# A trunk step on eight cores: the first key slice loaded ahead of the core's own rows

## The chip, the cores and the metric

The kernel runs on all 8 cores of one Trainium2 chip, the same program on each with its own inputs. The metric is device time of the slowest core in microseconds (us). Before the change three runs gave a median of 740.16 us (739.5 to 740.78).

## The reference: what is computed

One layer of a decoder trunk, for a prompt of 512 tokens and 8 sample sequences of 8 tokens, width 2048, in fp32. Cut to what matters here:

```
z = rmsnorm(x, norm1_g) @ w_in              # one projection, split by columns:
bg, cg, xt, q, k, v, o, ig, fg = split(z)   # 3 x 1024 conv, q and k 512, v and o 1024, gates
y_conv = rmsnorm(bg * conv3(cg * xt), conv_out_g)
h = mlstm(q / sqrt(128), k, v, ig, fg)      # 4 heads, matrix memory
x = x + concat(y_conv, sigmoid(o) * rmsnorm(h)) @ w_out
x = x + (silu(rmsnorm(x, norm2_g) @ wg) * (rmsnorm(x, norm2_g) @ wu)) @ wd     # d_ff 5632
y = rmsnorm(x, final_norm_g)
```

Each core owns 64 prompt rows and one sample sequence of 8 rows: 72 own rows, with 2 halo rows for the convolution. Keys are needed of all 512 prompt tokens, so every core computes them all.

## The kernel before

**Weights as a stream.** All weights come as 392 pieces of 128 x 1024 fp32 (512 KB), in the order of the list STREAM; SyncE (SP) issues them one after another into a ring of raw buffers, and waits before an issue until the piece that held the buffer has been used (line 400; the issue itself is line 404). fp32 precision comes from two rounded parts: ScalarE (ACT) copies a raw piece into a rounded high part (line 910, `whi<-raw`), VectorE (DVE) subtracts it and leaves the low part in place (line 1212, `wlo<-raw,whi`). TensorE (PE) then does three matmuls for each of the piece's two k tiles: high times high, high times low, low times high (lines 494 to 496, six matmuls of 512 columns for a piece). ACT and DVE split pieces strictly in stream order: a call `ahead(n)` splits all pieces up to number n, and whatever the program puts between two such calls stands in the same queue.

**The key phase.** Eight steps, one for each key piece `k0` to `k7`. For each of two k tiles a step does a pass of 19 matmuls (`keys_of`): four heads of keys, a block of values, gate sums, and the sample rows (`x8hl`, both parts of the 8 sample rows beside 32 zero columns). The tokens come in four slices of 1 MB (`xr`); a k tile of them is turned by four PE transposes (`turn_tokens`, `tr0` to `tr15`, line 545) into one PSUM bank, bank 0, and leaves it as a rounded high part by ACT (`xThi`, line 956) and a low part by DVE (`xTlo`, line 1254). The next `tr` may be written when `xTlo` has been taken. Between the passes of a step PE does four pieces of the projections of the own rows: q in the first two steps, then c0, x0, b0.

**The own rows.** `xo` (72 + 2 rows) is turned by 16 transposes into three PSUM banks (`xo0` to `xo2`, line 534), scaled by DVE (`xof`, line 1241), rounded by ACT (`xohi`, line 929) and split by DVE (`xolo`, line 1275). Before the change this stands at the very start, and the pieces q0 and q1 come ahead of k0; the sample rows are copied out of `xohi` and `xolo` by GpSimd.

**Order and banks.** Each engine's order is written out by hand. FIRST_USES lists which use takes which of four PSUM banks, in order; the next use of a bank waits until the one before it is freed (`open_use`). STREAM gives the order of the pieces, WITH_KEYS the pieces of the own projections that go with the keys.

**The end.** After the key phase come c1, x1, b1, the memory's scores and values, the output projection (`out`), gate and up projections (`g`, `u`, 11 chunks each), and the down projection (`down0` to `down3`, 22 pieces each). The last gate chunk's hidden values are turned and split inside down0 (`tf10`, `hhi`, `hlo`).

Of the kernel before, what the change touches and what calls it, by code (L numbers as in the profile page):

```python
# [85 lines left out]
EARLY = 2  # L86
STREAM = WITH_KEYS[:EARLY]
for j in range(PIECES):
    STREAM += [("k", j)] + WITH_KEYS[max(j * GROUP, EARLY):(j + 1) * GROUP]
# [16 lines left out]
FIRST_USES = [("xo0", 1), ("xo1", 2), ("xo2", 3), ("tr0", 0), ("tr1", 0)]  # L106
for j in range(PIECES):
    if j < PIECES - 1:
        FIRST_USES += [(f"tr{2 * j + 2}", 0)]
# [4 lines left out]
    FIRST_USES += {2: [("tq", 0)], 5: [("gates8", 0)], 6: [("tu0", 0)], 7: [("tg", 0)]}.get(j, [])  # L114
    FIRST_USES += {1: [("q", 3)], 3: [("c0", 3)], 5: [("x0", 3)], 7: [("b0", 3)]}.get(j, [])
# [30 lines left out]
def trunk(nc):  # L146
# [15 lines left out]
    with ExitStack() as ctx:  # L162
# [14 lines left out]
        xr = place("xr", [P, 4, ST, XQ])  # L177
        yg, gf = place("yg", [T, D], late), place("gf", [1, D], late)
# [82 lines left out]
        cv = place("cv", [P, PER, CW])  # L261
        G = [P, ST + 1, H]
# [123 lines left out]
        x_rest = sem("x_rest")  # L386
# [6 lines left out]
        def _(sp):  # L393
# [12 lines left out]
            sp.dma_start(xo[0:T, :], x_own).then_inc(xo_in, 16)  # L406
            sp.dma_start(xo[T:TH, :], x_slots[OWN0 - HALO:OWN0, :]).then_inc(halo_in, 16)
# [9 lines left out]
            for n in range(len(STREAM)):  # L417
                if n == 1:
                    sp.dma_start(xr[:, 0, :, 0:XQ // 2], by_tile[:, :, 0:XQ // 2]).then_inc(x_in[0], 16)
                if STREAM[n][0] == "k" and STREAM[n][1] in (2, 4, 6):  # L420
                    load_tokens(STREAM[n][1] // 2)
                    load_values(STREAM[n][1] // 2)
# [14 lines left out]
        def _(pool):  # L437
# [5 lines left out]
            pool.memset(x8hl[:, :, 0:K8].bitcast(F32), 0.0)  # L443
# [3 lines left out]
            pool.tensor_copy(x8hl[:, :, K8:K8 + TS], xohi[:, :, S8].bitcast(F32))  # L447
            pool.tensor_copy(x8hl[:, :, K8 + TS:], xolo[:, :, S8].bitcast(F32)).then_inc(x8_ok, 1)
# [19 lines left out]
        def _(pe):  # L468
# [68 lines left out]
            def turn_tokens(k):  # L537
# [3 lines left out]
                if k == 2:  # L541
                    pe.wait_ge(x_rest, 16)
# [5 lines left out]
            def keys_of(k):  # L548
# [26 lines left out]
                if k == 0:  # L575
                    pe.wait_ge(x8_ok, 1)
# [38 lines left out]

            pe.wait_ge(warm_ok, 1)
            for _ in range(3):
                pe.matmul(bank("xo0")[0:T, :], junk[:, 0:T], junk[:, 0:N], start=True, stop=True)
            pe.wait_ge(ident_in, 16)
            pe.wait_ge(xo_in, 16)  # L620
            pe.wait_ge(halo_in, 16)
# [6 lines left out]
            open_use("GK")  # L628
            turn_tokens(1)

            def between_keys(j):

                def piece(i):
                    chunk, n = WITH_KEYS[j * GROUP + i]
                    if j * GROUP + i >= EARLY:
                        (own if chunk in ("q", "b0") else with_halo)(chunk, (n,))

                piece(0)
                if j < PIECES - 1:
                    turn_tokens(2 * j + 3)  # L640
                piece(1)
# [7 lines left out]
                piece(2)  # L649
                if j == 2:  # L650
# [12 lines left out]
                piece(3)  # L663

            for j in range(PIECES):
                keys_of(2 * j)
                if j < PIECES - 1:
                    turn_tokens(2 * j + 2)
                keys_of(2 * j + 1)
# [204 lines left out]
            for f in range(FCH):  # L874
                open_use(f"g{f}")
                project(f"g{f}", [(bank(f"g{f}")[0:T, :], x2_hi, x2_lo, every)], normed if f == 0 else None)
                if f:
                    hidden(f - 1)
                open_use(f"u{f}")
# [8 lines left out]
            for n in range(CH):  # L888
                if n == 1:
                    pe.wait_ge(gf_in, 16)  # L890
                    for i in range(CH):
# [915 lines left out]
```

## Time and profile before

| what | value |
| --- | --- |
| median of three runs | 740.16 us |
| the profiled execution's own time | 745.27 us |
| its span (core 1, the slowest; others 736.0 to 743.7 us) | 743.7 us |
| PE busy | 696.1 us (94%) |
| DVE busy | 565.5 us (76%) |
| ACT busy | 476.8 us (64%) |
| HBM read | 212.71 MB |
| the weights' DMA queue | 87.9% of 16 engines' span |
| line 1212, low parts, 392 | 464.1 us, 1221 ns each |
| line 910, high parts, 392 | 401.6 us, 1055 ns each |

The page's busy shares are averages over a key phase and a long stream of weights, which have different limits. Matmul times are modelled: a matmul of 512 columns is shown with 390 ns, and the next one starts 230 ns after it at the full clock, so the distances of starts are read here, not the durations. The granted clock (PEclk) is given as a share: 1.00 is the level of 2.4 GHz, 0.50 that of 1.2 GHz. The profiled execution lies some 5 us above the median.

### The profile page before, as it was taken

How to read it: one execution, taken by the hardware profiler on the slowest of the kernel's cores; microseconds unless marked ns; L12 is line 12 of the kernel's file. 1: busy time of each engine (PE TensorE's matmuls, PEld its weight loads, DVE VectorE, ACT ScalarE, POOL GpSimd, SP SyncE). 2: the span in 40 equal slices, each digit the busy share in tenths (PEclk: the TensorE clock that was granted, in tenths of full speed). 3: DMA queues.
4: the chain of work that ended last, by engine and by line, in shares of the span. 5: the costliest groups of instructions: out<-in, count | busy, mean ns of one | idle time of the engine just before them, and what ended most of it. 6: DMA issues, size and time to landing. Idle time of an engine off the chain costs nothing.

```text
span 743.7 us, 11866 instructions; the slowest of 8 cores (736.0 to 743.7 us)
## 1 busy us (share of the span) xinstructions
PE 696.1 (94%) x3212; PEld 447.1 (60%) x3212; DVE 565.5 (76%) x672; ACT 476.8 (64%) x558; POOL 37.3 (5%) x81
## 2 busy tenths in 40 slices
PE   5899999989999999998999999889899869999985
PEld 2577777646788876555666666545555436566553
DVE  2585454687968787988999878788888778877784
ACT  2475544773554766778877777677766767666663
POOL 0007200000012300000000000000000000000000
PEclk7999999999999999999999999999999989999998
DMA  8979662685997899999999999999999999999991
GB/s 228 321 224 304 197 187 60 204 275 170 285 335 233 272 329 345 291 319 332 317 341 328 326 338 320 338 324 329 340 318 334 331 328 337 321 335 332 329 318 46
DMA packets 62861, 214.69 MB, mean 289 GB/s; under 512 B 6878, under 2 KB 10334, under 8 KB 62723
## 3 DMA queue, kind: packets, MB, share of 16 engines
q1 hardware_dynamic: 61626, 212.06, 87.9%
q10 hardware_dynamic: 1172, 1.88, 0.9%
q8 instruction: 29, 0.48, 0.3%
q14 instruction: 34, 0.28, 0.1%
HBM read 212.71 MB, written 1.20 MB: 288 GB/s over the span
## 4 chain that ended last, share of the span: by engine, by line
PE 58%; SPq 15%; DMA 11%; DVE 6%; issue 5%; ACT 3%; ACTq 0%; DVEq 0%
SPq L404 15%; PE ps L494 13%; PE ps L495 12%; PE ps L496 12%; DMA raw<-w_ffn 8%; PE ps L469 4%; DVE wlo L1212 3%; DMA raw<-w_down 3%; PE ps L560 3%; PE ps L562 2%; PE ps L561 2%; ACT whi L910 2%; PE ps L545 1%; PE ps L775 1%; PE ps L777 1%
## 5 line engine op out<-in xcount | busy, mean ns | idle before, releaser
L1212 DVE TENSOR_TENSOR wlo<-raw,whi 128x1024 fp32r<-128x1024 f32 x392 | 464.1, 1221 | 96.8 <-ACT whi L910 87.5
L910 ACT ACTIVATE whi<-raw 128x1024 fp32r<-128x1024 f32 x392 | 401.6, 1055 | 126.1 <-DMA raw<-w_ffn 51.9
L494 PE MATMUL ps<-whi,xn2hi 128*72 128x512 f32 x352 | 139.7, 397 | 12.9 <-DVE wlo L1212 12.4
L495 PE MATMUL ps<-whi,xn2lo 128*72 128x512 f32 x352 | 138.5, 394 | 0.0
L496 PE MATMUL ps<-wlo,xn2hi 128*72 128x512 f32 x352 | 138.5, 393 | 0.0
L494 PEld LDWEIGHTS ps<-whi,xn2hi 128*72 128x72 f32 x352 | 49.8, 141 | 55.7 <-issue 28.5
L494 PE MATMUL ps<-whi,hhi 128*72 128x512 f32 x176 | 71.3, 405 | 10.5 <-DVE wlo L1212 10.4
L495 PE MATMUL ps<-whi,hlo 128*72 128x512 f32 x176 | 70.8, 402 | 0.0
L496 PE MATMUL ps<-wlo,hhi 128*72 128x512 f32 x176 | 70.6, 401 | 0.0
L494 PE MATMUL ps<-whi,xohi 128*72 128x512 f32 (+1 forms) x144 | 59.2, 411 | 10.4 <-DVE wlo L1212 10.3
L496 PEld LDWEIGHTS ps<-wlo,xn2hi 128*72 128x72 f32 x352 | 49.7, 141 | 31.6
L495 PEld LDWEIGHTS ps<-whi,xn2lo 128*72 128x72 f32 x352 | 49.8, 141 | 27.0
L495 PE MATMUL ps<-whi,xolo 128*72 128x512 f32 (+1 forms) x144 | 57.5, 400 | 0.0
L496 PE MATMUL ps<-wlo,xohi 128*72 128x512 f32 (+1 forms) x144 | 57.5, 399 | 0.0
L494 PEld LDWEIGHTS ps<-whi,hhi 128*72 128x72 f32 x176 | 25.5, 145 | 30.1 <-issue 15.8
L496 PEld LDWEIGHTS ps<-wlo,hhi 128*72 128x72 f32 x176 | 25.5, 145 | 16.6 <-issue 1.3
L495 PEld LDWEIGHTS ps<-whi,hlo 128*72 128x72 f32 x176 | 25.6, 146 | 15.5 <-issue 1.1
L494 PEld LDWEIGHTS ps<-whi,xohi 128*72 128x72 f32 (+1 forms) x144 | 20.8, 144 | 23.3 <-issue 13.6
L956 ACT ACTIVATE xThi<-ps,vecs_s 128x512 fp32r<-128x512 f32 x16 | 11.0, 687 | 31.6 <-PE ps L545 31.6
L496 PEld LDWEIGHTS ps<-wlo,xohi 128*72 128x72 f32 (+1 forms) x144 | 20.8, 145 | 13.2 <-issue 0.8
L469 PE MATMUL ps<-sm,xr 128*128 128x256 f32 x128 | 28.8, 379 | 0.0
L495 PEld LDWEIGHTS ps<-whi,xolo 128*72 128x72 f32 (+1 forms) x144 | 20.9, 145 | 9.8 <-issue 0.4
(326 smaller groups left out, 718.5 us busy)
## 6 DMA issues: line engine op xcount, KB each, us to landing
raw<-w_ffn SPq DMA_DIRECT2D x176, 512.0 KB, 19.0
raw<-w_down SPq DMA_DIRECT2D x88, 512.0 KB, 19.2
raw<-w_mix SPq DMA_DIRECT2D x48, 512.0 KB, 9.9
raw<-w_conv SPq DMA_DIRECT2D x48, 512.0 KB, 5.7
raw<-w_out SPq DMA_DIRECT2D x32, 512.0 KB, 8.9
xr<-x_slots SPq DMA_DIRECT2D x3, 1024.0 KB, 12.4
vraw<-w_kvg SPq DMA_DIRECT2D x4, 272.0 KB, 13.0
xr<-x_slots SPq DMA_DIRECT2D x2, 512.0 KB, 12.5
```

Source lines behind the costliest of these rows:

```text
L404: sp.dma_start(raws[at_of[n]][:].rearrange("p k c -> p (k c)"), arrays[chunk][j]).then_inc(w_in[n % FLIGHT], 16)
L469: mm = lambda out, w, x, k, n: pe.matmul(out, w, x, start=k == 0, stop=k == n - 1)
L494: pe.matmul(out, hi(k), whi[:, kk, c], start=k == 0, stop=False)
L495: pe.matmul(out, lo(k), whi[:, kk, c], start=False, stop=False)
L496: ins = pe.matmul(out, hi(k), wlo[:, kk, c], start=False, stop=k == last)
L545: ins = pe.transpose(bank(f"tr{k}")[:, t * P:(t + 1) * P], xr[:, k // 4, t, (k % 4) * P:(k % 4 + 1) * P], ident)
L560: pe.matmul(out, hi, xhi, start=k == 0, stop=False)
L561: pe.matmul(out, hi, xlo, start=False, stop=False)
L562: return pe.matmul(out, lo, xhi, start=False, stop=last)
L910: act.activation(hi_of[piece][:], raws[at_of[piece]][:], ACT.Copy).then_inc(hi_ok, 1)
L956: act.activation(xThi[:, k % 2], src, ACT.Copy, scale=V["g1"][:, k:k + 1]).then_inc(xThi_ok, 1)
L1212: tt(los[j][:], raws[j][:], hi_of[piece][:].bitcast(F32), ALU.subtract).then_inc(lo_ok, 1)
```

## The change

The stream now begins with k0 and k1, with no piece of the own projections in the first step; the eight steps take 0, 4, 4, 8, 4, 4, 4 and 4 pieces. The 8 sample rows are loaded apart (`xs`, 64 KB), turned first, and split straight into `x8hl` by ACT and DVE. The first token slice is loaded whole behind k0; the own rows are loaded behind k1, and turned in the first two steps: block 0 and 1 in step 0, block 2 in step 1. All three use PSUM bank 3, and so does q behind them. PE gets five warming matmuls on `junk` instead of three, and two more behind the first two token transposes.

```
-EARLY = 2
-STREAM = WITH_KEYS[:EARLY]
+IN_STEP, at = [], 0
+for count in (0, 4, 4, 8, 4, 4, 4, 4):
+    IN_STEP.append(WITH_KEYS[at:at + count])
+    at += count
...
-FIRST_USES = [("xo0", 1), ("xo1", 2), ("xo2", 3), ("tr0", 0), ("tr1", 0)]
+FIRST_USES = [("xs", 1), ("tr0", 0), ("tr1", 3)]
...
-            sp.dma_start(xo[0:T, :], x_own).then_inc(xo_in, 16)
-            sp.dma_start(xo[T:TH, :], x_slots[OWN0 - HALO:OWN0, :]).then_inc(halo_in, 16)
+            sp.dma_start(xs[:], x_sample).then_inc(xs_in, 16)
...
                 if n == SLOT_OF["k", 0]:
+                    load_tokens(0)
                     load_values(0)
-                    sp.dma_start(xr[:, 0, :, XQ // 2:], by_tile[:, :, XQ // 2:XQ]).then_inc(x_rest, 16)
+                if n == SLOT_OF["k", 1]:
+                    sp.dma_start(xo[0:T, :], x_own).then_inc(xo_in, 16)
+                    sp.dma_start(xo[T:TH, :], x_slots[OWN0 - HALO:OWN0, :]).then_inc(halo_in, 16)
...
-            for b in range(3):
-                turn_own(b)
-            own("q", (0,))
+            pe.wait_ge(xs_in, 16)
+            for k in range(KT):
+                ins = pe.transpose(bank("xs")[:, k * TS:(k + 1) * TS], xs[:, k * P:(k + 1) * P], ident[0:TS, 0:TS])
+            ins.then_inc(use_ready, 1)
             turn_tokens(0)
-            own("q", (1,))
+            turn_tokens(1)
+            warm(2)
```

The work in the later steps moves with the pieces (q's copy and its transposes, the squares of the own rows and their mean one step later). Ahead of the down projection, ACT splits down0's pieces up to 6 before the last hidden values and up to 12 before a table load (before: up to 3), DVE two pieces before the last product `hc` and up to 5 before `hlo`; the four matmuls that spread `final_norm_g` (`gf`) move from down1 into the last four gate chunks. One split (b0's last piece plus 7) moves ahead of the gates' cumulative terms.

DVE's queue in the key phase, from the end of the small constants (`stack`) to the fifth token tile. Before:

```order
L1269 MEMSET stack 48x72
L1270 TENSOR_TENSOR stack<-consts_s 16x8 [waits step]
L1346 TENSOR_TENSOR mso<-sso 74x1 [waits sqo_ok]
L1231 TENSOR_SCALAR mso<-mso 74x1 [waits step]
L1232 RECIPROCAL mso<-mso 74x1 [waits step]
L1212 TENSOR_TENSOR wlo_185<-raw_184,whi_194 128x1024 [waits hi_ok]
L1212 TENSOR_TENSOR wlo_187<-raw_186,whi_195 128x1024 [waits hi_ok]
L1248 TENSOR_TENSOR ghl<-vraw,ghl 128x4x8 [waits vhi_ok]
L1249 TENSOR_TENSOR vlo<-vraw,vhi 128x4x128
L1212 TENSOR_TENSOR wlo_189<-raw_188,whi_196 128x1024 [waits hi_ok]
L1212 TENSOR_TENSOR wlo_191<-raw_190,whi_171 128x1024 [waits hi_ok]
L1254 SCALAR_TENSOR_TENSOR xTlo<-ps,vecs_s,xThi 128x512 [waits use_ready,xThi_ok]
```

The same place now (the first two rows are again the constants' end):

```order
L1296 MEMSET stack 48x72
L1297 TENSOR_TENSOR stack<-consts_s 16x8 [waits step]
L1229 TENSOR_TENSOR wlo_178<-raw_177,whi_172 128x1024 [waits hi_ok]
L1229 TENSOR_TENSOR wlo_180<-raw_179,whi_173 128x1024 [waits hi_ok]
L1275 TENSOR_TENSOR ghl<-vraw,ghl 128x4x8 [waits vhi_ok]
L1276 TENSOR_TENSOR vlo<-vraw,vhi 128x4x128
L1229 TENSOR_TENSOR wlo_182<-raw_181,whi_174 128x1024 [waits hi_ok]
L1229 TENSOR_TENSOR wlo_184<-raw_183,whi_171 128x1024 [waits hi_ok]
L1281 SCALAR_TENSOR_TENSOR xTlo<-ps,vecs_s,xThi 128x512 [waits use_ready,xThi_ok]
L1267 TENSOR_TENSOR xof<-ps,vecs_s 128x296 [waits xTlo_ok,use_ready]
L1302 TENSOR_TENSOR xolo<-xof,xohi 128x296 [waits xof_ok,xohi_ok]
```

The three small operations on `mso` have moved on, and the last block of the own rows (`xof`, `xolo`) now stands behind the fifth token tile, which itself still comes behind the same splits and constants.

PE's queue at the end of the fourth key pass, before (`whi_173` is the high part of piece q4, which follows the pass at once):

```order
L581 MATMUL ps<-xTlo,ghl 16x512
L585 MATMUL ps<-whi_172,x8hl 48x512
L586 MATMUL ps<-wlo_179,x8hl 48x512
L494 MATMUL ps<-whi_173,xohi 72x512 [waits hi_ok,lo_ok]
L495 MATMUL ps<-whi_173,xolo 72x512
L496 MATMUL ps<-wlo_181,xohi 72x512
```

The same place now (`whi_196` and `wlo_201` are the parts of q0; use_free3 says that PSUM bank 3 has been read out):

```order
L584 MATMUL ps<-xTlo,ghl 16x512
L588 MATMUL ps<-whi_195,x8hl 48x512
L589 MATMUL ps<-wlo_199,x8hl 48x512
L499 MATMUL ps<-whi_196,xohi 72x512 [waits use_free3,hi_ok,lo_ok,xohi_ok,xolo_ok]
L500 MATMUL ps<-whi_196,xolo 72x512
L501 MATMUL ps<-wlo_201,xohi 72x512
```

The first piece of q now stands here, and the wait for bank 3 with it; its holder ahead of q is the third block of the own rows, which DVE frees behind the rows shown above.

PE's queue at the start of the program, before:

```order
L618 MATMUL ps<-junk 72x512 [waits warm_ok]
L618 MATMUL ps<-junk 72x512 x2
L534 MATMUL ps<-consts_s,xo 128x74 [waits ident_in,xo_in,halo_in]
L534 MATMUL ps<-consts_s,xo 128x74 x15
L494 MATMUL ps<-whi_170,xohi 72x512 [waits use_free3,hi_ok,lo_ok,xohi_ok,xolo_ok]
```

and now (L548 are the transposes `tr0` and `tr1`, L563 the first matmul of the first key pass):

```order
L621 MATMUL ps<-junk 72x512 [waits warm_ok]
L621 MATMUL ps<-junk 72x512 x4
L628 MATMUL ps<-consts_s,xs 128x8 [waits ident_in,xs_in]
L628 MATMUL ps<-consts_s,xs 128x8 x15
L548 MATMUL ps<-consts_s,xr 128x128 [waits x_in0]
L548 MATMUL ps<-consts_s,xr 128x128 x7
L621 MATMUL ps<-junk 72x512 x2
L563 MATMUL ps<-xThi,whi_171 128x512 [waits use_free1,xTlo_ok,hi_ok,lo_ok]
```

Key pass 0 no longer has q0, q1 and the 16 transposes of the own rows ahead of it.

## Rows read from the trace of the kernel before

**Rows 1.** Busy time of each engine, clock and DMA by stretch, core 1.

```profile
core 1: us, PE busy (x) PEld busy (x) DVE busy (x) ACT busy (x) POOL busy (x), PEclk, DMA share, GB/s
...
45.00:150.00 105.00, 105.00 (x511) 73.87 (x510) 59.26 (x84) 56.89 (x77) 18.38 (x8) 1.00 0.61 190
...
200.00:260.00 60.00, 60.00 (x355) 50.70 (x355) 43.95 (x64) 34.31 (x45) 16.35 (x56) 1.00 0.87 282
260.00:712.00 452.00, 427.60 (x1874) 256.92 (x1873) 378.17 (x368) 320.32 (x356) 1.16 (x8) 0.99 1.00 328
```

**Rows 2.** SP's waits in 40 to 150, 260 to 420, 560 to 743 us.

```profile
SPq L400 <- PE ps L586: 68.1, 7, 15.5
...
SPq L400 <- PE ps L496: 42.7, 38, 4.4
...
SPq L431 <- ACT yg L1198: 26.4, 1, 26.4
```

**Rows 3.** Timeline of PE to its first key pass: start, us, instruction [idle, releaser].

```profile
1.92 4.29 PE L618 MATMUL ps<-junk 128*72 128x512 f32 x6 [1.92 <-DVE junk L1235]
...
8.81 2.21 PE L534 MATMUL ps<-consts_s,xo 74*128 74x74 f32 x16 [2.60 <-DMA consts_s<-consts]
...
22.14 0.67 PE L494 MATMUL ps<-whi,xohi 128*72 128x512 f32 x1 [3.27 <-DVE wlo L1212]
...
24.74 0.96 PE L545 MATMUL ps<-consts_s,xr 128*128 128x128 f32 x4
25.45 0.49 PE L560 MATMUL ps<-xThi,whi 128*128 128x512 f32 x1
```

**Rows 4.** First token load: SP's issue, and the issue table (us to landing).

```profile
2.29 0.53 SPq L419 DMA_DIRECT2D xr<-x_slots  x1
...
xr<-x_slots SPq DMA_DIRECT2D x1, 512.0 KB, 10.8
```

**Rows 5.** Stretches of the start, columns as in rows 1.

```profile
0.00:10.00 10.00, 5.49 (x16) 2.40 (x17) 0.66 (x3) 1.49 (x2) 0.94 (x7) 0.92 0.68 192
...
22.00:24.00 2.00, 1.86 (x5) 1.14 (x6) 1.83 (x3) 0.18 (x1) 0.00 (x0) 0.51 1.01 352
```

**Rows 6.** Timeline of PE from pass 0's end to tr5.

```profile
29.95 0.60 PE L545 MATMUL ps<-consts_s,xr 128*128 128x128 f32 x4
30.30 0.48 PE L560 MATMUL ps<-xThi,whi 128*128 128x512 f32 x1
...
34.79 0.60 PE L545 MATMUL ps<-consts_s,xr 128*128 128x128 f32 x4
...
47.22 0.39 PE L494 MATMUL ps<-whi,xohi 128*72 128x512 f32 x1
...
48.61 0.60 PE L545 MATMUL ps<-consts_s,xr 128*128 128x128 f32 x4
```

**Rows 7.** Timeline of DVE between the fourth and fifth token tiles.

```profile
36.34 0.75 DVE L1254 SCALAR_TENSOR_TENSOR xTlo<-ps,vecs_s,xThi 128x512 fp32r<-128x512 f32 x1 [2.61 <-ACT xThi L956]
37.35 2.36 DVE L1212 TENSOR_TENSOR wlo<-raw,whi 128x1024 fp32r<-128x1024 f32 x2 [0.27 <-ACT whi L910]
...
41.64 0.16 DVE L1346 TENSOR_TENSOR mso<-sso 74x1 f32<-74x1 f32 x1
...
42.26 2.36 DVE L1212 TENSOR_TENSOR wlo<-raw,whi 128x1024 fp32r<-128x1024 f32 x2
...
47.51 0.74 DVE L1254 SCALAR_TENSOR_TENSOR xTlo<-ps,vecs_s,xThi 128x512 fp32r<-128x512 f32 x1
```

**Rows 8.** Timeline of the own rows' blocks on DVE and ACT.

```profile
10.77 0.62 DVE L1241 TENSOR_TENSOR xof<-ps,vecs_s 128x444 f32<-128x444 f32 x1 [0.26 <-PE ps L534]
11.48 0.57 ACT L929 ACTIVATE xohi<-xof 128x444 fp32r<-128x444 f32 x1 [0.31 <-DVE xof L1241]
11.65 0.47 DVE L1241 TENSOR_TENSOR xof<-ps,vecs_s 128x296 f32<-128x296 f32 x1 [0.27 <-DVE xof L1241]
```

**Rows 9.** Timeline of PE: first matmul after two waits in the down projection.

```profile
597.25 0.42 PE L494 MATMUL ps<-whi,hhi 128*72 128x512 f32 x1 [3.62 <-DVE wlo L1212]
...
711.56 0.67 PE L494 MATMUL ps<-whi,hhi 128*72 128x512 f32 x1 [2.17 <-DVE wlo L1212]
```

More of the change, by code:

```diff
@@ L648, in between_keys @@
                     ins.then_inc(use_ready, 1)
-                piece(2)
-                if j == 2:
+                pieces(2, 3)
+                if j == 3:
                     pe.wait_ge(qtok_ok, 1)
@@ L662, in between_keys @@
                     ins.then_inc(use_ready, 1)
-                piece(3)
+                pieces(3, None)
             for j in range(PIECES):
@@ L878, in _ @@
                     hidden(f - 1)
+                if f >= FCH - CH:
+                    pe.wait_ge(gf_in, 16)
+                    open_wide("gf", f - (FCH - CH))
+                    pe.matmul(wide("gf", f - (FCH - CH))[0:T, :], ones[0:1, 0:T], gf[:, (f - (FCH - CH)) * N:(f - (FCH - CH) + 1) * N],
+                              start=True, stop=True).then_inc(wide_ready, 1)
                 open_use(f"u{f}")
@@ L888, in _ @@
             for n in range(CH):
-                if n == 1:
-                    pe.wait_ge(gf_in, 16)
-                    for i in range(CH):
-                        open_wide("gf", i)
-                        pe.matmul(wide("gf", i)[0:T, :], ones[0:1, 0:T], gf[:, i * N:(i + 1) * N], start=True,
-                                  stop=True).then_inc(wide_ready, 1)
                 open_use(f"down{n}")
@@ L925, in _, with own_high @@
             act.activation(spare[:, 0:1], spare[:, 2:3], ACT.Sqrt)
-            for b in range(3):
-                act.wait_ge(xof_ok, b + 1)
+            act.wait_ge(xof_ok, 1)
+            act.activation(x8hl[:, :, K8:K8 + TS], xsf, ACT.Copy).then_inc(x8_ok, 1)
+            def own_high(b):
+                act.wait_ge(xof_ok, b + 2)
                 k = slice(b * XB, min((b + 1) * XB, KT))
@@ L1181, in _ @@
                 ahead(LAST[f"u{f}"] + (AHEAD if f < FCH - 1 else 0))
-            ahead(SLOT_OF["down0", 3])
+            ahead(SLOT_OF["down0", 6])
             hidden_high(FCH - 1)
+            ahead(SLOT_OF["down0", 12])
             act.activation(spare[:, 3:4], r2[:], ACT.Sqrt)
@@ L1235, in _, with own_float @@
             dve.memset(junk[:, 0:N], 0.0).then_inc(warm_ok, 1)
+            dve.memset(x8hl[:, :, 0:K8].bitcast(F32), 0.0)
             dve.wait_ge(vec_in, 16)
-            for b in range(3):
+            src, free = use("xs")
+            tt(xsf, src[:, 0:KT * TS].rearrange("p (k s) -> p k s", s=TS),
+               V["g1"].unsqueeze(2).to_broadcast([P, KT, TS]), ALU.mult).then_inc(xof_ok, 1)
+            dve.wait_ge(xof_ok, 1)
+            dve.sem_inc(free, 1)
+            dve.wait_ge(x8_ok, 1)
+            tt(x8hl[:, :, K8 + TS:], xsf, x8hl[:, :, K8:K8 + TS].bitcast(F32), ALU.subtract).then_inc(x8_ok, 1)
+            def own_float(b):
                 src, free = use(f"xo{b}")
@@ L1660, in _ @@
                 dve.sem_inc(up_free, 1)
-            ahead(SLOT_OF["down0", 3])
+            ahead(SLOT_OF["down0", 5])
             hidden_low(FCH - 1)
```

107 lines of the change are left out of this document (60 added, 47 removed).

## The prediction, made before the result was known

> **What bounds the kernel now.** I read the stretches first, then SP's waits, then the timelines of the first 50 us. The stretches show two regimes [rows 1]. From 45 to 150 us PE has no gap (105 of 105 us) and the DMA engines are busy 61% of the time, so PE sets the pace and the transfers wait for it. From 260 to 712 us the DMA share is 1.00 at 328 GB/s, and PE, DVE and ACT all have time left. SP's waits say the same [rows 2]: in 40 to 150 us SP waits 68.1 us for buffers that key passes (line 586) hold; in 260 to 420 us still 42.7 us, in short pieces; in 560 to 743 us for no buffer at all, only for the output at the very end. So the end is given by how early the stream of weights becomes continuous, and that by how early PE gets through the key phase. A us that PE gains or loses before 260 us should arrive at the end in full. One that it gains in the down projection should not arrive, for the transfers there neither stop nor wait.
>
> **The end's edits: nothing.** PE waits 3.62 us ahead of 597.25 us in the down projection [rows 9], and the additional splits should take such waits away. But SP waits for no buffer there, and PE then waits for weights sooner instead. The four `gf` matmuls move between stretches of the same kind. The split that moves ahead of the gates' cumulative terms is one split, half of 2.36 us [rows 7], early in place of late; I count nothing, and 1.2 us to either side.
>
> **The start.** Before, the first key pass begins at 25.45 us [rows 3]. Now its time, T0, follows from the first token slice. Its first half was issued at 2.29 us and landed 10.8 us later, at 13.1 us [rows 4]. Ahead of it, itself included, stood 576 + 16 + 512 + 512 KB from SP and 112 KB of constants, 1728 KB; now, with the whole slice of 1024 KB, 64 + 512 + 1024 + 112 = 1712 KB. I take 13.1 us again. tr0 and tr1 at 0.71 us each (24.74 to 25.45 [rows 3]) make 1.4; the two warming matmuls are four of the passes of which six take 4.29 us [rows 3], so 2.9. T0 = 17.4 us. Splitting the sample rows ends earlier, since they are turned from about 8.8 us on, when the identity matrix is there, as the own rows were [rows 3]. GpSimd's copies of the sample rows go, and its memset is DVE's now, in a time in which DVE waits for the first data: nothing.
>
> Bounds: at the rate of the first 10 us, 192 GB/s [rows 5], 1.75 MB have moved by 9.1 us, and T0 can't be below 9.1 + 1.4 + 2.9 = 13.4; if the slice, being twice as long, lands 2 us later, T0 is 19.4.
>
> That row also decides about order. When the half slice landed at 13.1 us, more than the 1.77 MB up to it had moved, for at 192 GB/s these take 9.2 us: later transfers share the engines. The Trainium skill (page "DMA: Bandwidth & Descriptors", section "Queues, rings and completion order") states that completion isn't first in, first out for the DMAs of one issuing engine; the trace agrees, by those 3.9 us. By strict order the forecast below would be some 4 us lower, by the rule it stands.
>
> **What the early start runs into.** A key pass takes 4.49 us (30.30 to 34.79), a token transpose 0.35 (29.95 to 30.30), a piece 1.39 (47.22 to 48.61) [rows 6]. In step 0 there are now no pieces. Count from the start of tr3, S. PE goes through tr3 0.35, own block 1 at about 0.5, pass 2, tr4 0.35, own block 2 at 0.35, pass 3: it reaches q0 at S + 10.5. But q0 needs PSUM bank 3, which the third own block held, and DVE reads that out behind a long queue. Before, xTlo of tr3 ended 2.30 us after tr3 began (37.09 against 34.79), and from there to xTlo of tr4 DVE had 10.42 us of work (37.09 to 47.51 [rows 7]): six splits, constants, a value slice and `mso`. Now the same six splits stand there, and more. Block 1 comes ahead: xof 0.62, xohi on ACT 0.57 [rows 8] with 0.1 for each handing over, and then q0's high part on ACT (half of the 2.36 for two, estimated), which puts the first split 2.3 us later than before. `mso` goes (41.64 to 42.26, 0.62). Behind xTlo of tr4 (0.74) comes xof of block 2 (0.47 [rows 8]), with 0.2 for two handings over. So bank 3 is free at S + 2.3 + 10.42 + 2.3 - 0.62 + 0.74 + 0.47 + 0.2 = S + 15.8. PE waits 5.3 us for it. A queue that before came out just in time (xTlo of tr4 ends at 48.25, tr5 starts at 48.61 [rows 6, 7]) is now late.
>
> **The sum.** Compare at tr5. Before, it begins 13.82 us after tr3 (34.79 to 48.61), with q0 to q4 done. Now it begins at S + 15.8 + 1.39 = S + 17.2 with q0 alone done; the four other pieces are 5.56 us of PE work still to come, so it stands as S + 22.75. The new order is level with the old if S = 34.79 - 8.93 = 25.86. S is T0 plus two passes, one transpose and own block 0 (0.5): T0 + 9.83. Level means T0 = 16.0; with 17.4 the key phase is 1.4 us late. From there on DVE and ACT have time again (59 and 57 of 105 us [rows 1]), and PE runs without gaps as before.
>
> To that comes the clock. After a wait of 3.27 us PE started at 22.14 us at the lower level, 1.2 GHz (PEclk 0.51 in 22 to 24 us [rows 3, 5]) and was at the full one from 25.45: 3.3 us in which 1.5 us of work are lost (a distance of 0.43 instead of 0.23 us between matmuls). After 3.62 us it kept the full clock at 597.25, after 2.17 us at 711.56 it didn't (0.42 and 0.67 us for one matmul [rows 9]). For a wait of 5.3 us I take half of 1.5, so 0.75. Sum: + 1.4 + 0.75 = + 2.15 us. On the profiled execution that is 745.27 + 2.15 = 747.4; it lies 5.1 us above the median, which becomes 740.16 + 2.15 = 742.3.
>
> **Rivals.** *The wall doesn't stand* (faster): if DVE gets through its queue so that bank 3 is free when PE comes, at S + 10.5, every 5.3 us is won: level would be T0 = 21.3, and 17.4 gives - 3.9 us, 736.3. For it speaks that DVE is busy little more than half of the key phase; against it that all of its rows there stand ahead of the freeing, and the rows before show no gap in them. It decides from the point at which the wait at q0 is under 1.4 us. Chance 0.17.
>
> *The tokens land early* (the same): the slice lands at 11 us, T0 is near 15.3, and the wall takes it back: - 0.7 + 0.75, 740.2. Rows of 2 KB instead of 1 KB in the token load may help; the sharing of engines speaks against. Chance 0.2.
>
> *The down projection's waits do count*: PE's last wait there (2.17 us and 1.5 at the lower clock [rows 9]) goes, - 2 beside + 2.15: 740.3. Against it stands that the wait at 711.56 is behind down2's result, which the change leaves where it is. Chance 0.08.
>
> *The whole slice lands late*: T0 19.4, + 3.4 and the whole 1.5 for the clock: 745.1. Chance 0.1. The forecast has 0.45.
>
> **Numbers.** Predicted 742.3; the forecast's own range, with T0 from 16 to 18.5 and the clock's loss from 0 to 1.5, is 740.2 to 744.2. About 0.2% (1.5 us) can be told from no change. The forecast lies mostly above that, the two middle rivals within it, so: faster 0.19, same 0.29, slower 0.52. The range reaches from 736.0, the wall's rival, to 745.5.
>
> **What would show it.** In the profile after: the first key pass at 16 to 18.5 us, not 25.45. A wait of PE of 4 to 6 us at q0 (the line of `whi,xohi`), released by DVE's `xof`, at about 38 to 43 us, and PEclk below 1.00 right behind it. No buffer waits of SP in the down projection, and no wait ahead of down0's pieces. If the wait at q0 is absent, the wall's rival has won, and the end comes some 4 us earlier; if the wait is there and the end is earlier all the same, the passing on of delays to the end is wrong.

## The result, and the profile after

The changed kernel takes 760.28 us (median of four runs, 758.39 to 762.21), the kernel before beside it 740.47: a ratio of 1.027, interval 1.0239 to 1.030. Forecast were 742.3 us, and 736.0 to 745.5 as the range. The sign was right, the size missed by 18 us. The experiments ran on four chips, with the kernel before beside them on each; 18 of those runs, nine of them of the kernel before, in which a pair or half a chip ran at a mean clock of 0.80 to 0.90, are left out of all counts, and the ratios of the experiments leave out the runs with a fall (defined below) too, while a time in us beside a ratio is the median of all runs.

The stretches of the profiled execution (core 7, 762.21 us, span 760.6) show where the time is. They answer [rows 1, 5]; the last three columns are PEclk, DMA share and GB/s:

```profile
0.00:10.00 10.00, 7.13 (x26) 2.84 (x26) 1.38 (x5) 1.96 (x4) 0.47 (x6) 1.00 0.77 197
...
20.00:36.00 16.00, 15.36 (x84) 11.58 (x81) 9.00 (x19) 8.93 (x13) 0.00 (x0) 1.00 1.00 335
36.00:40.00 4.00, 0.32 (x2) 0.00 (x0) 4.00 (x6) 0.51 (x1) 0.00 (x0) 0.89 0.96 328
40.00:44.00 4.00, 1.44 (x4) 0.90 (x5) 2.60 (x5) 1.40 (x2) 0.00 (x0) 0.50 0.27 105
46.00:50.00 4.00, 4.00 (x20) 2.50 (x19) 1.15 (x4) 3.59 (x6) 0.00 (x0) 1.00 0.74 193
52.00:60.00 8.00, 8.00 (x34) 5.99 (x33) 3.73 (x4) 1.77 (x3) 0.00 (x0) 0.81 0.30 115
100.00:150.00 50.00, 50.00 (x223) 36.08 (x222) 21.15 (x33) 20.52 (x27) 0.00 (x0) 0.79 0.41 126
200.00:210.00 10.00, 10.00 (x54) 7.56 (x54) 8.08 (x19) 7.76 (x9) 0.00 (x0) 0.81 0.43 138
220.00:260.00 40.00, 40.00 (x240) 34.36 (x239) 30.34 (x46) 19.77 (x28) 9.77 (x40) 1.00 0.88 293
260.00:712.00 452.00, 433.08 (x1941) 267.07 (x1939) 379.45 (x374) 324.50 (x361) 7.20 (x24) 1.00 0.99 326
```

Two things stand out. The forecast's wait is there: PE idle in 36 to 44 us, and the clock at its lower level, 0.50, behind it. And there is something that the forecast doesn't have: from 51 us to about 211 us the granted clock is 0.79 to 0.81, between the two levels, while PE is busy nearly all the time (39.01 of 40 us in 60 to 100 us, 50.00 of 50 in 100 to 150 us). Before, it was 1.00 from 45 to 150 us and from 200 to 260 us [rows 1]. The instruction counts show what it costs: 223 matmuls in 100 to 150 us, where the same work at the full clock makes 254 (a run of the changed kernel without it, below). All eight cores of this execution have it: 0.79 to 0.81 in 52 to 60 and in 100 to 140 us, and a mean clock of 0.941 to 0.947. Of the other three executions no trace was kept, but their mean clocks are 0.943 to 0.950, except on one pair: in the fourth, cores 4 and 5 have 0.986 and 0.990 and end at 745.4 and 737.3 us, the six others at 753.1 to 759.4 us.

The start and the wait, on PE, answering [rows 3, 6]:

```profile
10.93 1.07 PE L548 MATMUL ps<-consts_s,xr 128*128 128x128 f32 x8 [1.90 <-DMA xr<-x_slots]
11.83 3.58 PE L621 MATMUL ps<-junk 128*72 128x512 f32 x4
14.43 1.21 PE L563 MATMUL ps<-xThi,whi 128*128 128x512 f32 x1
...
20.86 0.57 PE L539 MATMUL ps<-consts_s,xo 74*128 74x74 f32 x6 [0.64 <-DMA xo<-x_own]
...
25.76 0.60 PE L548 MATMUL ps<-consts_s,xr 128*128 128x128 f32 x4
...
42.56 0.67 PE L499 MATMUL ps<-whi,xohi 128*72 128x512 f32 x1 [6.24 <-ACT xohi L941]
...
45.16 1.01 PE L548 MATMUL ps<-consts_s,xr 128*128 128x128 f32 x4
45.87 0.53 PE L499 MATMUL ps<-whi,xohi 128*72 128x512 f32 x1
```

The first key pass begins at 14.43 us, 11 us earlier than before; then PE stands for 6.24 us in front of q0, and tr5 (the transpose at 45.16) begins 3.45 us earlier than before, with q0 alone done instead of q0 to q4. The chain that ends the wait, on DVE and ACT, answering [rows 7, 8]: xTlo of tr4, the third own block, its high part. DVE frees bank 3 at 41.88 us; what PE waits for last is the high part on ACT, to 42.42 us.

```profile
40.41 0.74 DVE L1281 SCALAR_TENSOR_TENSOR xTlo<-ps,vecs_s,xThi 128x512 fp32r<-128x512 f32 x1
41.41 0.47 DVE L1267 TENSOR_TENSOR xof<-ps,vecs_s 128x296 f32<-128x296 f32 x1 [0.26 <-DVE xTlo L1281]
```

```profile
41.97 0.45 ACT L941 ACTIVATE xohi<-xof 128x296 fp32r<-128x296 f32 x1 [5.46 <-DVE xof L1267]
```

Last, SP, answering [rows 2, 4]: one group of issues in the timeline that is 35.57 us long, since SP stands in it behind buffers, then the third slice of tokens and that of values (`vraw`), which is queued behind; and SP's waits in 40 to 150 us and at the end.

```profile
25.57 35.57 SPq L410 DMA_DIRECT2D raw<-w_conv  x8
61.19 0.43 SPq L417 DMA_DIRECT2D xr<-x_slots  x1
61.66 0.50 SPq L420 DMA_DIRECT2D vraw<-w_kvg  x1
```

```profile
SPq L406 <- PE ps L589: 58.5, 5, 19.1
SPq L406 <- PE ps L501: 36.0, 24, 8.7
...
SPq L439 <- ACT yg L1215: 25.8, 1, 25.8
```

Behind 560 us SP again waits for nothing but the output. So the time is lost ahead of 260 us, as the forecast said it would have to be; the question is what else happened there.

### The profile page after: what moved, and what is told of

It reads as the page before. It is cut to its first block, busy times and chain, and to the rows that moved or that the text cites. A ratio compares the mean times of both kernels' runs of the same rounds, so it can differ in the third digit from the quotient of the medians.

```text
span 760.6 us, 11917 instructions; the slowest of 8 cores (752.8 to 760.6 us)
## 1 busy us (share of the span) xinstructions
PE 718.9 (95%) x3236; PEld 463.3 (61%) x3236; DVE 567.6 (75%) x675; ACT 477.9 (63%) x559; POOL 37.5 (5%) x78
## 4 chain that ended last, share of the span: by engine, by line
PE 48%; DMA 26%; SPq 11%; issue 5%; ACT 4%; DVE 4%; ACTq 0%; DVEq 0%
DMA raw<-w_ffn 15%; SPq L410 11%; PE ps L499 10%; PE ps L500 10%; PE ps L501 10%; DMA raw<-w_down 7%; PE ps L474 4%; ACT whi L919 3%; DVE wlo L1229 2%; DMA xo<-x_own 2%; PE ps L563 2%; PE ps L564 2%; PE ps L565 2%; DMA vraw<-w_kvg 2%; PE ps L785 1%
## 5 line engine op out<-in xcount | busy, mean ns | idle before, releaser
L499 PE MATMUL ps<-whi,xohi 128*72 128x512 f32 (+1 forms) x144 | 63.0, 437 | 6.3 <-ACT xohi L941 6.2
L500 PE MATMUL ps<-whi,xolo 128*72 128x512 f32 (+1 forms) x144 | 61.3, 426 | 0.0
L501 PE MATMUL ps<-wlo,xohi 128*72 128x512 f32 (+1 forms) x144 | 61.3, 425 | 0.0
L499 PEld LDWEIGHTS ps<-whi,xohi 128*72 128x72 f32 (+1 forms) x144 | 22.8, 158 | 20.1 <-issue 9.5
L501 PEld LDWEIGHTS ps<-wlo,xohi 128*72 128x72 f32 (+1 forms) x144 | 22.7, 158 | 14.2 <-issue 0.7
L967 ACT ACTIVATE xThi<-ps,vecs_s 128x512 fp32r<-128x512 f32 x16 | 10.9, 686 | 30.3 <-PE ps L548 30.3
L500 PEld LDWEIGHTS ps<-whi,xolo 128*72 128x72 f32 (+1 forms) x144 | 22.9, 159 | 10.8 <-issue 0.4
L563 PE MATMUL ps<-xThi,whi 128*128 128x512 f32 x64 | 28.8, 450 | 0.0
```

The lines of the kernel that those rows point to most:

```text
L499: pe.matmul(out, hi(k), whi[:, kk, c], start=k == 0, stop=False)
L500: pe.matmul(out, lo(k), whi[:, kk, c], start=False, stop=False)
L501: ins = pe.matmul(out, hi(k), wlo[:, kk, c], start=False, stop=k == last)
L563: pe.matmul(out, hi, xhi, start=k == 0, stop=False)
L967: act.activation(xThi[:, k % 2], src, ACT.Copy, scale=V["g1"][:, k:k + 1]).then_inc(xThi_ok, 1)
```

## The experiments

Three theories stood at first: that the wait at q0, with its stop and restart, brings on the 0.81 (A); that the earlier, denser run of key passes does (B); that it belongs to the chip or the hour (D). Further letters are explained where they come in. A run counts below as one with a fall (of the granted clock to 0.81) if the slower core of a pair (0 and 1, 2 and 3, ...) ends 9 us or more behind the earliest pair at a mean clock under 0.965.

**No wait at q0 (e1, e10).** In step 1, VectorE and ScalarE take tile 4 and the third own block ahead of the other work instead of behind it (the lines that take them out of the old place are left out here); the constants come one step later.

```
 VectorE, at the head of step j:          ScalarE, likewise:
+    if j == 1:                           +    if j == 1:
+        ahead(first + 2)                 +        ahead(first + 2)
+        turned_low(4)                    +        turned_high(4)
+        own_float(2); own_low(2)         +        own_high(2)
-    if j == 0:                     (ahead of small_constants())
+    if j == 1:
```

> The changed kernel with VectorE and ScalarE reordered only: turned token parts of tile 4, the own rows' third block and their halves come ahead of the splits of q2 and q3, the first values and the next key slice, and the small constants one step later, so that bank 3 is free at about 36 us and TensorE does not wait 6.24 us at q0. Theory A (the wait at q0, with its stop and restart, brings on the granted clock of 0.81 from 51 to 211 us): no 0.81 after 50 us, granted clock 1.00 in 50:200, time 735 to 739 us. Rival B (the denser, earlier run of key passes brings it on, wait or no wait): 0.81 from about 45 to 51 us on, time 752 to 757 us, which is the changed kernel's 760 less the wait.

> The changed kernel with VectorE and ScalarE reordered so that TensorE does not wait at q0, a second time. Theory E: 0.992 to 0.997 of the kernel before in runs without a fall, cores of a pair 5 to 7 us apart, and still runs in which a pair falls to 0.81 from about 20 us on, at about 1.015. Rival A (the fall belongs to the wait at q0): no run with a pair at a mean clock of 0.94 to 0.96.

Measured: 0.9945 of the kernel before (0.9928 to 0.9962; 745.6 against 749.8 us, on a chip on which all kernels are 1% slower) and 0.9939 (0.9915 to 0.9962; 738.9 against 742.4). The wait is gone. What comes next shows on the slowest core of e10:

```profile
34.80 0.39 PE L499 MATMUL ps<-whi,xohi 128*72 128x512 f32 x1
...
70.30 0.63 PE L548 MATMUL ps<-consts_s,xr 128*128 128x128 f32 x4 [3.51 <-DVEq L1289]
```

```profile
64.78 0.23 ACT L960 ACTIVATE ghl<-vraw 128x32 fp32r<-128x32 f32 x1 [5.79 <-DMA vraw<-w_kvg]
```

```profile
51.11 0.50 SPq L420 DMA_DIRECT2D vraw<-w_kvg  x1
```

```profile
48.00:52.00 4.00, 4.00 (x21) 2.67 (x20) 2.61 (x4) 1.06 (x1) 0.00 (x0) 1.00 0.25 40
```

Above are PE, ACT, SP and one stretch. q0 starts without idle time. But at 70 us PE loses 3.51 us: ACT had waited 5.79 us for the third values slice, and DVE and the turned tile behind it came late (that this is the reason is tested in e11). The slice was issued only at 51.11 us, behind weights that waited for buffers, while the DMA engines were nearly idle (share 0.25 in 48 to 52 us). And in 3 of e10's 11 runs one pair of cores still fell to a mean clock of 0.94 to 0.95, at 750 to 753 us: theory A in its simple form is out.

**Zeros in place of the wait (e2, e6).**

```
+    if j == 1:
+        for _ in range(7):
+            pe.matmul(bank("GK")[0:48, :], junk[:, 0:48], junk[:, 0:N], start=False, stop=False)
     pieces(0, 1)
```

> The changed kernel with seven multiplications by zeros (48 rows, 512 columns, added to the gate sums as zeros) on TensorE in front of q0, where it waits 6.24 us; the wait ends when it did, but TensorE works through most of it. Theory A (the idle stretch of TensorE and the restart bring on the 0.81): no half clock behind q0, no 0.81, 740 to 743 us. Rival B (the early dense passes): 0.81 as before from about 51 us, 757 to 762 us. Rival C (what counts is the load that stops and comes back, and zeros are no load): 0.81 though TensorE is kept busy and the clock stays at full level at q0, 757 to 762 us.

> The changed kernel with seven multiplications by zeros in front of q0, a second time, now several runs: Theory A2 (TensorE that stands for 6 us and starts again brings it on): no run with 0.81 at 51 to 212 us, 750 to 753 us. Rival C (what matters is the load that stops, zeros are none): runs with 0.81, at 766 us or more, beside runs without.

Measured: 752.58 against 749.76 us in one run, then 1.0046 (1.0026 to 1.0066); 2 of 10 runs had a pair fallen, at 758 to 759 us. PE doesn't stop at q0 and the clock stays at its full level there (stretches of e6's slowest core):

```profile
36.00:40.00 4.00, 4.00 (x10) 1.11 (x9) 4.00 (x6) 0.00 (x0) 0.00 (x0) 1.00 0.86 326
40.00:46.00 6.00, 5.89 (x25) 3.03 (x24) 3.52 (x5) 3.12 (x5) 0.00 (x0) 1.00 0.31 109
```

The stop, then, isn't needed for a fall, though no trace shows where in the two runs it began. Whether the load that pauses matters (rival C) these runs don't tell.

**The wait in the kernel before (e3, e8).** GpSimd fills a buffer, rewritten later, five times from the end of tile 4 on, and PE waits for it in front of q2.

```
+    pool.wait_ge(use_ready, USE["tr4"] + 1)
+    for n in range(5):
+        pool.memset(suffix[:]...[:, 0:2048], 0.0).then_inc(hold, 1); pool.wait_ge(hold, n + 1)
     ...
+    if j == 1: pe.wait_ge(hold, 5)
     piece(0)
```

> The kernel before with one wait added: TensorE waits in front of q2, where it arrives at about 47.2 us, for GpSimd, which fills a buffer (rewritten later) five times from the end of the turned tile 4 at about 43 us on, some 10 us. Theory A (a stop of about 6 us at this place brings on the 0.81): the granted clock falls to 0.81 within 10 us behind the wait and stays there for some 150 us; 764 to 770 us. Rival B (the early dense passes are the cause, which this kernel does not have): clock 1.00 in 60:200, time 740 + about 6 of wait + 0.8 of clock = 746 to 749 us.

> The kernel before with the added wait of 5.6 us in front of q2, now several runs: Theory A2 (a wait alone does not bring on the 0.81 without the early key passes): all runs 755 to 759 us, 5.6 us of wait and some 2 us of half clock over the kernel before, clock 1.00 in 60:200. Rival A (the wait alone does, in some runs): runs at 770 us or more.

Measured: 757.98 against 749.76 us, then 1.0105 (1.0077 to 1.0132), 749.9 against 741.4; no run of the eight had a fall. PE and the stretches behind its wait (e3):

```profile
52.94 0.67 PE L499 MATMUL ps<-whi,xohi 128*72 128x512 f32 x1 [5.60 <-POOL suffix L452]
```

```profile
52.00:56.00 4.00, 3.06 (x9) 1.94 (x10) 0.00 (x0) 0.00 (x0) 0.57 (x1) 0.50 0.00 0
56.00:60.00 4.00, 4.00 (x19) 2.62 (x18) 0.90 (x2) 1.53 (x3) 0.00 (x0) 0.96 0.41 133
60.00:100.00 40.00, 40.00 (x187) 28.70 (x186) 21.95 (x22) 22.70 (x31) 18.19 (x8) 1.00 0.77 237
```

A wait of 5.60 us in the key phase costs 8.2 to 8.5 us at the end: the wait, the half clock behind it (until some 56.3 us, 3.3 us at nearly twice the distance between matmuls, so about 1.5 us), and 1 us more. The delay arrives in full, as the forecast assumed, and in these eight runs a restart alone didn't bring on the 0.81. That is weaker than it looks: on e3's chip no run of any kernel had a fall, and beside e8's seven runs the changed kernel and its variants on that chip had one in 7 of 24.

**The end's edits alone, in the kernel before (e4).** The edits behind the key phase as in the change's diff: the four broadcasts of `gf` moved into the last up projections, and

```
 ScalarE:  -    ahead(SLOT_OF["down0", 3])             +    ahead(SLOT_OF["down0", 6])   and, behind hidden_high, 12
 VectorE:  -    (AHEAD if f < FCH - 1 else 0)          +    (AHEAD if f < FCH - 1 else 2)
           -    ahead(SLOT_OF["down0", 3])             +    ahead(SLOT_OF["down0", 5])
                                                       +    ahead(LAST["b0"] + 7)
```

> The kernel before with the change's edits behind the key phase alone: two more splits of weights ahead of the last hidden part and of the last gate, three more on ScalarE ahead of the square root's table, seven ahead of the gate sums' small operations, and the four broadcasts of the norm's gains moved ahead into the last up projections. Theory A, the forecast's step (they lie under the weight stream, which is continuous to 712 us): 739.5 to 740.8 us, no difference over 0.2%. Rival (the waits ahead of the down projection, 3.6 and 2.2 us, count): 736 to 739 us, faster by 0.2 to 0.5%.

Measured: 1.0002 (0.999 to 1.0014), 749.5 against 749.8 us. Nothing, as forecast.

**The changed kernel on four further occasions (e5, e9, e16, e18), without an edit.**

> The changed kernel again, on the chip of the first four experiments, where the kernel before takes 749.8 us instead of 740.5. Theory A2 (the long stretch at the clock of 0.81 belongs to this kernel's wait at q0 together with its early key passes, since neither the kernel before with a wait of 5.6 us nor this kernel without the wait showed it): 0.81 from about 51 to 212 us in most runs, 766 to 772 us, 2 to 3% over the kernel before. Rival D (it belongs to the chip or the hour of the first measurement): clock 1.00 in 50:200, and the time is that of the kernel before plus the forecast's 2 us, 750 to 753 us.

> The changed kernel once more, beside the three others on one chip, for its clock and its two waits. Theory E (three parts: TensorE's wait at q0, worth some 4 us with its restart; the third values slice, which lands late on the core of a pair that is behind, worth 1 to 4 us of TensorE's time there; and a fall to 0.81 of both cores of a pair some 5 us after dense passes begin, which comes in some runs and pairs): runs without a fall at 1.009 to 1.012 of the kernel before, runs with one pair fallen at 1.02, with all at 1.027. Rival A (the fall belongs to the wait at q0): every fall begins behind 46 us.

> The changed kernel again on the chip of the three variants: runs without a fall at 1.007 to 1.012 of the kernel before, and a fall of at least one pair in the key phase in more than half of the runs (13 of 15 so far), at 1.02. Theory E (the first passes and the restart behind the wait are two occasions for a fall): a larger share of runs with a fall than with both edits. Rival H (the dense passes alone): the same share.

> The changed kernel beside the run without warming: on a chip like the first, the second or the third, a fall of a pair in the key phase in more than half of the runs, 757 to 763 us; on a chip like that of the fourth, none, 1.006 of the kernel before.

On the chips of e5 and e9 the medians are 757.5 and 759.1 us (before: 741.4 and 742.4), but not as in the first measurement: in 7 of 10 runs one pair of cores ends late, and the slowest core is the time. On those of e16 and e18, 1 run of 11 had a fall, where more than half were expected for e16, and the ratios are 1.0062 (1.005 to 1.0075) and 1.0060 (1.0041 to 1.0079). So rival D holds in part: how often it falls depends on the chip or the hour. The changed kernel without a fall costs 0.6%, some 4.6 us; the few runs without one in e5 and e9, one of 748.9 us and two of 745.8 and 746.8 us, lie around that.

e5's trace has fallen and free cores side by side. Core 4, then core 0 of the same execution, and their spans:

```profile
14.00:19.00 5.00, 4.53 (x20) 3.33 (x21) 2.88 (x5) 1.12 (x2) 0.00 (x0) 1.00 1.02 216
20.00:36.00 16.00, 15.62 (x75) 12.54 (x76) 8.75 (x19) 8.43 (x12) 0.00 (x0) 0.81 1.00 332
100.00:150.00 50.00, 50.00 (x227) 36.37 (x226) 22.24 (x37) 21.16 (x28) 0.00 (x0) 0.81 0.41 132
180.00:200.00 20.00, 19.75 (x125) 12.73 (x124) 15.91 (x40) 6.92 (x11) 0.00 (x0) 1.00 0.72 223
...
20.00:36.00 16.00, 15.78 (x85) 11.68 (x82) 9.41 (x20) 9.33 (x13) 0.00 (x0) 1.00 0.99 329
100.00:150.00 50.00, 50.00 (x254) 35.38 (x253) 28.13 (x47) 25.71 (x36) 0.00 (x0) 1.00 0.45 134
```

```profile
core 0: 742.8 us, clock 0.984
...
core 4: 756.1 us, clock 0.950
core 5: 753.2 us, clock 0.950
core 6: 739.0 us, clock 0.988
```

On core 4 (and on core 5) the clock falls at 19 us, ahead of the wait at q0, and is full again by 180 us; 227 matmuls in 100 to 150 us against 254. Core 4 ends 13 us behind core 0. Here the wait can't be the cause, since it comes later.

**The constants later (e7).** VectorE's small constants move from step 0 to step 1 (the last two lines of e1's diff), nothing else.

> The changed kernel with one edit: VectorE's small constants and their sum come one step later, which frees bank 3 some 1.5 to 2 us sooner, so that TensorE waits about 4.3 us at q0 instead of 6.24. Theory A2: if the fall to 0.81 needs a wait of more than some length, the time is either 748 to 751 us (no fall) or 764 to 770 us (fall); the forecast's sum gives 2 us less than the changed kernel at the same clock. Rival D (no fall on this chip at all): 748 to 751 us in all runs.

Measured: 1.0041 (1.0022 to 1.006); 744.9 us in the median of the runs without a fall, 3 of 11 with one at 755 to 757. PE waits 4.2 us at q0, as expected; without a fall that is 0.41% over the kernel before, against 0.60 to 0.62% of the changed kernel on other chips. A shorter wait doesn't keep the fall away.

**The values one key slice earlier (e11).** SP issues the third and fourth slices of tokens and values ahead of the slices 3 and 5 of the key weights instead of 4 and 6.

```
-    if STREAM[n][0] == "k" and STREAM[n][1] in (2, 4, 6):
+    if STREAM[n][0] == "k" and STREAM[n][1] in (2, 3, 5):
         ...
-        load_values(STREAM[n][1] // 2)
+        load_values((STREAM[n][1] + 1) // 2)
```

> The changed kernel with the third and fourth loads of tokens and values moved one key slice ahead on SyncE's queue, where the transfers stand still behind a buffer that is not free yet (0.05 busy in 50:54); the wait at q0 stays. Theory E: TensorE is busy in 60:100 on all cores but for less than 0.5 us, the cores of a pair end within 3 us of each other instead of 5, and the time falls by 2.5 to 4 us against the changed kernel in runs without a fall, to 1.004 to 1.007. Rival F (the cores of a pair are apart for another reason, such as who comes first to the memory they share): the pairs stay 5 us apart, and the time falls by less than 1 us.

Measured: 1.0022 (0.9995 to 1.0049). Without a fall the median is 744.0 us against 746.3 of the changed kernel on the same chip (two runs there), so 2.3 us won, a little under the 2.5 to 4 us expected. On the six cores that didn't fall in its trace's key phase PE is busy 40.00 of 40 us in 60 to 100 us, and in the runs without a fall the two cores of a pair end 3 us apart in the median instead of 6 (2.7 before). Rival F is out. Tokens and values move together here, so the share of the values alone isn't shown. Five of 13 runs had a fall, and the trace has one of them, again ahead of the wait (core 2):

```profile
19.00:20.00 1.00, 0.48 (x5) 0.24 (x3) 0.00 (x0) 0.37 (x1) 0.00 (x0) 0.81 1.00 401
20.00:36.00 16.00, 16.00 (x76) 12.85 (x77) 9.14 (x19) 8.69 (x13) 0.00 (x0) 0.81 1.00 323
```

**Both edits (e12, e15).**

> Both edits: no wait at q0 and the values one key slice ahead. Theory E: 0.986 to 0.991 of the kernel before in runs without a fall, the best of all; granted clock 1.00 from 16 us on, TensorE without idle time from 15 to 150 us. Rival F: 0.992 to 0.997, as without the values' edit.

> Both edits again, beside the two variants of the start on one chip: 0.990 to 0.995 of the kernel before in runs without a fall in the key phase; falls of a pair in the key phase (a run at 749 us or more) in about a quarter of the runs, as in 11 of 41 runs so far of the kernels without the whole wait.

Measured: 0.9932 (0.9907 to 0.9957; 737.2 against 742.4 us) and 0.9926 (0.9913 to 0.9939; 743.5 against 748.9): faster than both kernels by a measurable amount, if not by as much as hoped for e12. From 15 us to 150 us PE has no idle time. SP's early issue, tr5 on PE, PE's stretch, and from the page the clock in 40 slices (e12, core 1):

```profile
25.27 3.15 SPq L420 DMA_DIRECT2D vraw<-w_kvg  x1
```

```profile
37.09 0.60 PE L548 MATMUL ps<-consts_s,xr 128*128 128x128 f32 x4
```

```profile
60.00:150.00 90.00, 90.00 (x442) 61.98 (x440) 54.60 (x86) 52.73 (x71) 19.72 (x8) 1.00 0.62 195
```

```profile
PEclk9999999999999999999999999999888868888998
```

The last line has a fall as well, from some 520 us on, in the stage that the transfers pace: this core has a mean clock of 0.951 and ends at 736.9 us, the last core at the full clock at 733.4. A fall costs 13 to 15 us in the key phase, and here some 3.5. Two of e12's seven runs had one in the key phase (750 and 752 us), none of e15's four.

**Two other starts (e13, e14), and e13's start in the changed kernel (e17).** Both e13 and e14 stand on both edits. e13 drops the two zero multiplications ahead of the first key pass and two of the five at the start; e14 puts one behind each three K products of the first three passes, twelve in all.

```
 e13, e17:                      e14, in keys_of:
-    warm(5)                         ins = three(wide("K", h), whi[:, c], wlo[:, c])
+    warm(3)                    +    if k < 3:
     ...                        +        pe.matmul(bank("GK")[0:48, :], junk[:, 0:48],
-    warm(2)                    +                  junk[:, 0:N], start=k == 0, stop=k == 0)
```

> Both edits (no wait at q0, values early), and without the two zero multiplications in front of the first key pass and with three instead of five at the start, so that the first passes begin at the half clock on every core. Theory G (a fall in the key phase belongs to the beginning of dense passes at the full clock on both cores of a pair at once): no run with a pair at 746 us or more, time without a fall 1.5 to 2.5 us over that of both edits. Rival H (it belongs to the dense passes themselves, wherever they begin): falls in about a quarter of the runs, as with both edits.

> Both edits, and a multiplication by zeros behind every three of the K products in the first three key passes, 12 in all, which thins the dense start and costs some 11 us. Theory G2 (the step from nothing to dense passes brings on the fall): no run with a pair fallen in the key phase, 745 to 749 us. Rival H: falls in about a quarter of the runs, at 760 us or more, beginning a few us behind the third pass or earlier.

> The changed kernel with three instead of five zero multiplications at the start and none in front of the first key pass, so that the first passes begin at the half clock on every core; the wait at q0 stays. Theory G (a fall in the key phase begins with dense passes that start at the full clock): the first passes no longer bring one on, but the restart at q0, which also ramps from the half to the full clock, is as before: falls in fewer runs than the changed kernel beside it, or none if the restart is no occasion; without a fall 1 to 2 us over it. Rival H (the dense passes themselves, wherever and at whichever clock they begin): as many runs with a fall as the changed kernel beside it. If the chip shows no falls in either, this stays open.

Measured: e13 0.9941 (0.9928 to 0.9954), 1.2 us over both edits on that chip (744.7 and 743.5 in the medians without a fall); e14 1.0094 (1.0079 to 1.0109); e17 1.0074 (1.0053 to 1.0094) beside 1.0060 of the changed kernel. e13's passes do begin at the lower level (its core 0):

```profile
13.00:18.00 5.00, 4.21 (x10) 3.37 (x11) 2.77 (x5) 2.12 (x4) 0.00 (x0) 0.50 1.03 174
```

Neither e13 nor e14 had a fall, but nor had both edits on that chip, and e17 had one in 6 runs, the changed kernel beside it one in 6. On what brings a fall on these three say nothing: inconclusive. Without the four zero multiplications both kernels come out about 1 us longer, but the intervals overlap in both comparisons, so that isn't shown.

## Why the prediction was wrong, step by step

*What bounds the kernel: right.* A us ahead of 260 us arrives at the end nearly in full. With both edits, tr5 begins at 37.09 us with q0 done, which by the forecast's way of counting is 48.61 - 37.09 - 5.56 = 6.0 us ahead of before; the time is 5.1 and 5.4 us shorter.

*The end's edits: right*, 1.0002.

*T0: mis-sized by 3.0 us*, 14.43 instead of 17.4, within its bounds. The token slice was there at 10.9 us, not at 13.1: at the rate of the first 10 us, here 197 GB/s in the stretch's row, the forecast's 1712 KB (1.75 MB) are through at 8.9 us, so the slice came some 2.0 us behind that and not 3.9. By the rule of the Trainium skill that the forecast weighed (page "DMA: Bandwidth & Descriptors", section "Queues, rings and completion order") completion isn't first in, first out for one issuing engine; the trace agrees still, if less clearly, by those 2.0 us. Part of the gain went back at once: the first pass began at the half clock (0.50 in 12 to 15 us), and PE waited 0.64 us for the own rows. From T0 to tr3 it took 11.33 us, not 9.83.

*What the early start runs into: right, with one link of its chain left out.* PE reached q0 at S + 10.6 (forecast 10.5) and went on at S + 16.8 (15.8): 6.24 us for 5.3. DVE had freed bank 3 at S + 16.1, near the forecast; the rest is the third block's high part on ACT (0.45 us), which PE's queue also names as a wait and the sum lacks. The rival in which the wall doesn't stand had 736.3; e1 and e10, which take it away, have 0.994 of before, so 736.0 in the first measurement. That they agree is partly luck: the start came 3 us earlier than the rival reckoned, and the late values take some 2 us of it back.

*The clock behind the wait: mis-sized.* Not half of 1.5 but all of it: q0 took 2.60 us instead of 1.39 and tr5 0.71 instead of 0.35, + 1.57 for 0.75.

*The sum.* These errors cancel, by luck. At tr5's end the changed kernel stands 45.16 + 5.56 - 48.61 + 0.36 = 2.5 us behind, where 2.15 was forecast.

*"From there on DVE and ACT have time again, and PE runs without gaps as before": this step failed*, in two ways.

First, the sum stopped at tr5 and left out what stood in SP's queue. The kernel before issued the third values slice at 49.70 us, and ACT took it at 69.40 us without a wait:

```profile
49.70 0.50 SPq L415 DMA_DIRECT2D vraw<-w_kvg  x1
```

```profile
69.40 0.21 ACT L949 ACTIVATE ghl<-vraw 128x32 fp32r<-128x32 f32 x1
```

On cores without a fall the changed kernel needs it at 66 to 69 us, at most 3 us earlier, but issues it only at 59 to 61 us (61.66 in the first trace), behind weights that wait for buffers. There SP waits 31.8 us for buffers from 12 to 62 us, before 18.0. In e5, on core 7, whose clock didn't fall, ACT and then PE wait for it:

```profile
ACT ghl L960 <- DMA vraw<-w_kvg: 4.9, 1, 4.9
...
PE ps L548 <- DVEq L1284: 2.4, 1, 2.4
```

PE loses up to 3.5 us at 76 to 81 us, most on one core of a pair, and that core ends last (3.38 us on core 4 of e18, none on core 5; 743.5 and 736.6 us). On some cores, core 4 of e18 and core 7 of e9, a stretch at the half clock follows this wait too. The values' edit is worth 2.3 us (e9 to e11) and 2.0 (e10 to e12, runs without a fall). With it the sum closes: 2.5 + 2.2 = 4.7 us, and 0.60 to 0.62% of 741 to 749 us are 4.4 to 4.6. That is the whole cost of the change where the clock doesn't fall, 745 us in the first measurement, and 745.4 is where the pair without a fall ended there.

Second, the clock. "PEclk 1.00" was taken from the kernel before as if it were a property of the stage. In the first measurement's trace all four pairs were at 0.81 from 51 to 211 us in the key phase, where PE sets the pace, and this is the rest of the 20 us: 760.3 - 745 = 15. In that measurement's fourth run the fallen pairs end 11 to 14 us behind the free one, in e5 a fallen pair 13 us behind core 0.

*What brings the fall on is not settled.* Shown is: it comes to the two cores of a pair together, lasts about 160 us (51 to 211, 19 to 178), and costs 13 to 15 us in the key phase. In every trace that has one, PE had just come out of a wait of 0.4 to 6.2 us: the fall begins 4 to 5 us after the later core of the pair went on (in e5 and e11 with the first pass at 14.2 to 14.5 us, in e12 on core 1 at 519.95 us, behind a wait of 1.80), in the first trace some 8 us after it, 4 to 5 us behind the return to the full clock. But most such waits are followed by no fall, those in e3 and e8 among them, so this is an occasion and not shown as the cause. It doesn't need the wait at q0: in e5 and e11 it begins at 19 us, and in variants without the whole wait 10 of 39 runs on two chips had one, against 12 of 23 with it. A second occasion behind the wait would fit these counts and the first trace; but the chips differ more than the kernels do, and one chip showed none. In the kernel before no run of 71 on the four chips had a pair 9 us behind. In 9 of them a pair had a mean clock of 0.94 and ended at 742 to 746 us; no trace shows where in the span these fell.

## What to carry to other kernels

When an edit makes one engine early, follow the early engine past the first wait that it meets: what it asks for next may stand in an in-order queue behind transfers that wait for buffers, and a load with a place of its own can be issued ahead of them, which gave 2.0 to 2.3 us here. Where one engine paces a stage, put a price on its clock too: a granted clock of 1.00 in one trace says nothing of a changed order of work, or of another chip. And where the slowest of eight cores is the time, read the spans of all of them, since a late slice or a fallen clock on one pair is the whole difference.

## What the runs showed of the hardware

The granted clock stood at 0.81 for some 160 us at a time, on pairs of cores, with work at the full clock before and behind it. At 0.81 the key passes' matmuls of 512 columns start every 0.26 us instead of 0.23, so 12% fewer in a stretch. The Trainium skill (page "TensorE: Matmul & The Clock Gate", Part 1, "Seeing it yourself") states that a peak-current limiter takes a whole die to 13/16 of the full clock when dense matmuls run on three of its cores, and holds it there while the load lasts. The size agrees, 0.8125 against 0.81. The rest differs here: pairs fell while the other pair of the die stayed at 1.00 (e5, cores 4 and 5 beside 6), and the clock came back at 211 us though PE was busy all of 220 to 260 us.

A larger load can land earlier: the token slice of 1024 KB landed at 10.9 us, where its half of 512 KB, with rows half as long, had taken until 13.1 us.
